# Second layer's first projection: the norms under its blocks, values before queries, rotations one pair behind

**Profile.** The page is one execution under the profiler, slowest core; times in us unless marked ns, Lnnn a source line. Parts: engine busy times, 40 slices in busy tenths (PEclk is TensorE's granted clock), DMA queues, the critical chain, the costliest instruction groups (busy, mean ns, idle before and its releaser), DMA issues.

```text
span 1846.2 us, 36814 instructions
## 1 busy us (share of the span) xinstructions
PE 1669.4 (90%) x14881; PEld 1334.5 (72%) x14881; DVE 956.5 (52%) x1734; ACT 741.0 (40%) x1394; POOL 170.8 (9%) x270
## 2 busy tenths in 40 slices
PE   6888799896888888999998999999998799989997
PEld 6675578695666665876675887888776656779997
DVE  5643653476623224264756555245435555578584
ACT  6231434353211124225755333233326325565454
POOL 0010010004000001001422000000011002210000
PEclk9999999898999999999998999999998899989998
DMA  6598677669699996221011222222221310335552
GB/s 247 175 247 296 218 259 246 222 219 263 224 407 407 397 372 255 80 80 47 1 47 58 92 91 92 96 98 91 84 99 63 99 56 1 115 125 184 172 183 69
DMA packets 84849, 303.60 MB, mean 164 GB/s; under 512 B 10128, under 2 KB 12176, under 8 KB 84560
## 3 DMA queue, kind: packets, MB, share of 16 engines
q1 hardware_dynamic: 80576, 290.49, 45.0%
q0 software_dynamic: 2736, 7.35, 1.7%
q10 hardware_dynamic: 1376, 3.47, 0.5%
HBM read 347.14 MB, written 3.15 MB: 190 GB/s over the span
## 4 chain that ended last, share of the span: by engine, by line
PE 77%; DVE 11%; issue 4%; ACT 4%; DMA 3%; ACTq 0%; POOL 0%; SPq 0%; DVEq 0%
PE bank L946 50%; PE bank L891 14%; PE bank L1421 4%; DMA ring<-wall 3%; PE bank L1456 3%; PE bank L1441 3%; PE bank L970 2%; DVE w_lo L2115 2%; ACT w_hi L1647 1%; DVE BIG L2737 1%; PE bank L1433 1%; PE bank L1477 1%; DVE SV L2166 0%; DVE BIG L2409 0%; DVE BIG L2335 0%
## 5 line engine op out<-in xcount | busy, mean ns | idle before, releaser
L946 PE MATMUL bank<-BIG_f32r,w_hi 128*128 128x256 f32 (+1 forms) x2208 | 549.3, 339 | 24.9 <-DVE BIG_f32r L2130 16.1
L2115 DVE TENSOR_TENSOR w_lo<-ring,w_hi 128x1024 fp32r<-128x1024 f32 x260 | 322.7, 1250 | 331.4 <-ACT w_hi L1647 330.0
L946 PEld LDWEIGHTS bank<-BIG_f32r,w_hi 128*128 128x128 f32 x2208 | 380.6, 191 | 75.0 <-issue 26.8
L946 PE MATMUL bank<-BIG_f32r,w_lo 128*128 128x256 f32 (+1 forms) x1136 | 385.7, 339 | 0.0
L1647 ACT ACTIVATE w_hi<-ring 128x1024 fp32r<-128x1024 f32 x260 | 271.4, 1054 | 228.8 <-PE bank L946 158.4
L946 PE MATMUL bank<-AR_f32r,w_hi 128*128 128x256 f32 (+1 forms) x1066 | 270.6, 332 | 16.8 <-issue 9.4
L946 PEld LDWEIGHTS bank<-BIG_f32r,w_lo 128*128 128x128 f32 x1136 | 217.4, 191 | 25.0 <-issue 0.2
L946 PEld LDWEIGHTS bank<-AR_f32r,w_hi 128*128 128x128 f32 x1066 | 187.0, 193 | 38.0 <-issue 10.0
L946 PE MATMUL bank<-AR_f32r,w_lo 128*128 128x256 f32 (+1 forms) x448 | 148.1, 331 | 0.0
L946 PE MATMUL bank<-lnst_f32r,w_hi 128*128 128x256 f32 x318 | 99.6, 313 | 29.3 <-DVE w_lo L2115 25.6
L946 PE MATMUL bank<-XC_f32r,w_lo 128*128 128x256 f32 x424 | 125.4, 296 | 0.0
(11 more groups left out here) (361 smaller groups left out, 2224.2 us busy)
## 6 DMA issues: line engine op xcount, KB each, us to landing
ring<-wall SPq DMA_DIRECT2D x454, 512.0 KB, 4.5
BIG<-wall SPq DMA_DIRECT2D x92, 512.0 KB, 9.3
w_extra<-wall ACTq DMA_DIRECT2D x15, 2048.0 KB
w_extra<-wall ACTq DMA_DIRECT2D x15, 1024.0 KB
BIG<-t_rows POOLq DMA_DIRECT2D x16, 128.0 KB, 13.8
AR<-na_rows POOLq DMA_DIRECT2D x32, 64.0 KB, 7.3
w_extra<-wall SPq DMA_DIRECT2D x1, 2048.0 KB
na_rows<-rpb_pad POOLq DMA_DIRECT2D x1, 1792.0 KB, 32.3
```

Of the source, the lines that this page charges most:

```text
L946: ins = nc.tensor.matmul(o, l, r, start=start and n == 0, stop=stop and n == 2, **kw)
L2115: V.tensor_tensor(w_lo[:, i % SPLIT_RING, :], ring[:, t % RING, :], w_hi[:, i % SPLIT_RING, :].bitcast(F32), ALU.subtract).then_inc(w_spli ...
```

**Timings so far.**

| | before |
|---|---|
| median of 3 runs | 1846.22 us (1844.24 to 1850.81) |
| the profiled execution's own time | 1847.99 us |
| its span | 1846.2 us |
| PE busy | 1669.4 us (90%) |
| DVE busy | 956.5 us (52%) |
| ACT busy | 741.0 us (40%) |
| POOL busy | 170.8 us (9%) |
| mean granted TensorE clock | 0.959 |
| PE's share of the chain that ended last | 77% |
| DMA traffic | 303.60 MB, mean 164 GB/s |

**Computes.**

```python
def _odd_mixer(h, hc, w_in, cq_gain, ckv_gain, w_uq, w_ukv, w_out, need_ctx):
    def compress(t):
        c_q, c_kv, k_r = jnp.split(t @ w_in, (MLA_Q_LORA, MLA_Q_LORA + MLA_KV_LORA), axis=-1)   # (768, 1024)
        return _rms_norm_2(c_q, cq_gain), _rms_norm_2(c_kv, ckv_gain), k_r
    ...
    c_q, c_kv, k_r = compress(h)
    cc_q, cc_kv, kc_r = compress(hc)
    q_nope, q_rope = up_q(c_q)                         # 768 -> 16 heads x (64 + 32)
    q = jnp.concatenate([q_nope, _rope(q_rope, cos, sin)], axis=-1)
    k, v = up_kv(c_kv, _rope(k_r, cos, sin))           # 256 -> 16 heads x (64 + 64)
    kc, vc = up_kv(cc_kv, kc_r)
    y = _merge_heads(_dense_attention(q[:, :, None], k, v, kc, vc, MLA_SCALE)[:, :, 0]) @ w_out
```

**Change tried.**

- The weight stream has the two value tiles ahead of the query tiles and the two key tiles behind them (`l1uv`, `l1uk` in place of `l1ukv`); the host packs them in this order.
- TensorE: the key-value sums stand ahead of block 5 and the rotated key ahead of block 6. After each of the blocks 5 to 8 one query square is summed (`cq_square`), the fifth right behind, the sixth after the first value bank. The values follow, then the query projection, with the rotation of each pair one pair behind.
- ScalarE squares block by block. It feeds three split tiles of the query weights behind the ninth block, evicts the first value bank, takes the query root, evicts two more, makes the six high parts, and evicts the other five.
- VectorE norms the key-value part and rotates the key among its weight splits. The scratch of the key's rotation moves from `tq1` to `lnst`. Each pair's rotation follows the weight splits up to a given tile.

```diff
@@ -155,7 +155,7 @@
 def stream_plan():
     order = [("moe", 6 * (EXPERTS - 1))]
     order += [("l0in", 18), ("l0out", 8), ("l0upA", 24), ("l0downA", HF), ("l0upB", 20), ("l0downB", HF)]
-    order += [("l1in", 9), ("l1uq", 12), ("l1ukv", 4), ("l1out", 8), ("l1upA", 24), ("l1downA", HF), ("l1upB", 20),
+    order += [("l1in", 9), ("l1uv", 2), ("l1uq", 12), ("l1uk", 2), ("l1out", 8), ("l1upA", 24), ("l1downA", HF), ("l1upB", 20),
               ("l1downB", HF)]
     early = {item: t for t, item in enumerate(early_stream())}
     assert len(early) == len(IN_BLOCKS) + 4 * KC + 2 * ADA // P + 2 * KC
@@ -676,9 +676,11 @@
                 add(("l0g", j), ("l0v", j))
             add(*[("l0down", half, m) for m in range(KC)])
         add(("mean", "d"), ("var", "d"), ("rs", "d"))
-        add(*[("l1in", m) for m in range(9)], "cqms", "ckvms1")
-        add("krope", *[("uq", m) for m in range(8)], *[("qrope", m) for m in range(8)])
+        add(*[("l1in", m) for m in range(5)], "ckvms1", "cqms", ("l1in", 5), "krope", *[("l1in", m) for m in range(6, 9)])
         add(*[("v1", t, hf) for hf in range(2) for t in range(4)])
+        add(("uq", 0))
+        for m in range(1, 9):
+            add(*[("uq", n) for n in (m,) if n < 8], ("qrope", m - 1))
         add(*att_order("att3"))
         add(*[("l1out", m) for m in range(KC)], ("mean", "e"), ("var", "e"), ("rs", "e"))
         for half, chunks in enumerate((range(UP_A), range(UP_A, FF))):
@@ -1553,23 +1555,44 @@
 
             x = in_split(512)
             split_pair([("l1in", 0), ("l1in", 1)], "l1in", 0, x, [open_(("l1in", n)) for n in range(2)], 2 * KC)
+            def cq_square(k):
+
+                pe.wait_ge(sem("cq_sq"), k + 1)
+                mm(ps[job["cqms"][0]][:, 0:S], c_("ones"), sq1[:, k, 0:S], k == 0, k == 5, "cqms" if k == 5 else None)
+
             for n in range(2, 9):
+                if n == 5:
+                    b = open_("ckvms1")
+                    pe.wait_ge(sem("ckv_sq"), 1)
+                    for k in range(2):
+                        mm(b, c_("ones"), sq1[:, 6 + k, :], k == 0, k == 1, "ckvms1" if k == 1 else None)
+                    open_("cqms")
+                if n == 6:
+                    b = open_("krope")
+                    evacuated(pe, ("l1in", 2))
+                    mm(b[64:96, 0:S], c_("rot")[64:96, 64:96], kr1[64:96, 0:S], done="krope")
                 b = open_(("l1in", n))
                 w = 512 if n < 3 else S
                 split_linear(("l1in", n), "l1in", n * KC, KC, [q[:, :, 0:w] for q in x], b[:, 0:w])
-            b = open_("cqms")
-            pe.wait_ge(sem("cq_sq"), 1)
-            for k in range(6):
-                mm(b[:, 0:S], c_("ones"), sq1[:, k, 0:S], k == 0, k == 5, "cqms" if k == 5 else None)
-            b = open_("ckvms1")
-            for k in range(2):
-                mm(b, c_("ones"), sq1[:, 6 + k, :], k == 0, k == 1, "ckvms1" if k == 1 else None)
-            b = open_("krope")
-            evacuated(pe, ("l1in", 2))
-            mm(b[64:96, 0:S], c_("rot")[64:96, 64:96], kr1[64:96, 0:S], done="krope")
-            for m in range(8):
-                b = open_(("uq", m))
-                for q in range(2):
+                if n >= 5:
+                    cq_square(n - 5)
+            cq_square(4)
+
+            uv = hold("l1uv", 0, 2)
+            held_last()
+            pe.wait_ge(sem("ckv_normed1"), 2)
+            for hf in range(2):
+                for t in range(4):
+                    b = open_(("v1", t, hf))
+                    for k in range(2):
+                        mm(b, ckv1[:, k, t * P:(t + 1) * P],
+                           uv[k][:, hf * 512:(hf + 1) * 512], k == 0, k == 1,
+                           ("v1", t, hf) if k else None)
+                    if t == 0 and hf == 0:
+                        cq_square(5)
+            for m in range(9):
+                b = open_(("uq", m)) if m < 8 else None
+                for q in range(2 if m < 8 else 0):
                     for k in range(6):
                         n = (2 * m + q) * 6 + k
                         if n < 6:
@@ -1577,20 +1600,12 @@
                         split_product(b[:, q * S:(q + 1) * S], tile("l1uq", n // BLOCKS), n % BLOCKS, cq_hi[:, k, :],
                                       cq_lo[:, k, :], k == 0, k == 5,
                                       bank_ready[job[("uq", m)][0]] if q and k == 5 else None)
-            for m in range(8):
-                b = open_(("qrope", m))
-                evacuated(pe, ("uq", m))
-                mm(b[0:96, :], c_("rot")[0:96, 0:96], q1[0:96, 2 * m:2 * m + 2, :].rearrange("p a b -> p (a b)"),
-                   done=("qrope", m))
-            pe.wait_ge(sem("ckv_normed1"), 2)
-            ukv = hold("l1ukv", 0, 4)
-            for hf in range(2):
-                for t in range(4):
-                    b = open_(("v1", t, hf))
-                    for k in range(2):
-                        mm(b, ckv1[:, k, t * P:(t + 1) * P],
-                           ukv[k][:, hf * 512:(hf + 1) * 512], k == 0, k == 1,
-                           ("v1", t, hf) if k else None)
+                if m:
+                    b = open_(("qrope", m - 1))
+                    evacuated(pe, ("uq", m - 1))
+                    mm(b[0:96, :], c_("rot")[0:96, 0:96], q1[0:96, 2 * m - 2:2 * m, :].rearrange("p a b -> p (a b)"),
+                       done=("qrope", m - 1))
+            uk = hold("l1uk", 0, 2)
             pe.wait_ge(sem("q1_roped"), 8)
             pe.wait_ge(sem("kr_placed"), 4)
 
@@ -1598,7 +1613,7 @@
                 for t in range(4):
                     evacuated(pe, ("v1", t, hf))
             held_last()
-            attention("att3", ukv)
+            attention("att3", uk)
             for m in range(KC):
                 b = open_(("l1out", m))
                 split_linear(("l1out", m), "l1out", m * KC, KC, (y1_hi, y1_lo), b[:, 0:S],
@@ -2077,23 +2092,37 @@
                 else:
                     o, src = cq1[:, n - 3, :], b[:, 0:S]
                 frees(f(o, src, ACT.Copy), ("l1in", n))
-            for n in range(9):
-                evacuated(act, ("l1in", n))
-            f(sq1[:, 0:6, 0:S], cq1, ACT.Square)
-            tell(f(sq1[:, 6:8, :], ckv1, ACT.Square), "cq_sq")
-            act.wait_ge(sem("cq_ms"), 2)
-            f(lnst[:, 0, 0:S], lnst[:, 0, 0:S], ACT.Sqrt)
-            tell(f(lnst[:, 1, :], lnst[:, 1, :], ACT.Sqrt), "cq_rms")
+                if n == 1 or n > 2:
+                    evacuated(act, ("l1in", n))
+                if n == 1:
+                    evacuated(act, ("l1in", 0))
+                    tell(f(sq1[:, 6:8, :], ckv1, ACT.Square), "ckv_sq")
+                elif n > 2:
+                    tell(f(sq1[:, n - 3, 0:S], cq1[:, n - 3, :], ACT.Square), "cq_sq")
+                if n == 5:
+                    act.wait_ge(sem("ckv_ms"), 1)
+                    tell(f(lnst[:, 1, :], lnst[:, 1, :], ACT.Sqrt), "ckv_rms")
+            feed("l1uq", 0)
+
+            def values(n):
+
+                t, hf = n % 4, n // 4
+                frees(f(V1[:, t, hf * 512:(hf + 1) * 512], bank(act, ("v1", t, hf))[:, :], ACT.Copy), ("v1", t, hf))
+
+            values(0)
+            act.wait_ge(sem("cq_ms"), 1)
+            tell(f(lnst[:, 0, 0:S], lnst[:, 0, 0:S], ACT.Sqrt), "cq_rms")
+            values(1)
+            values(2)
             for k in range(6):
                 act.wait_ge(sem("cq_normed"), k + 1)
                 tell(f(cq_hi[:, k, :], cq1[:, k, :], ACT.Copy), "cq_high")
+            for n in range(3, 8):
+                values(n)
             for m in range(8):
                 feed("l1uq", ((2 * m + 1) * 6 + 5) // BLOCKS)
                 frees(f(q1[0:96, 2 * m:2 * m + 2, :], bank(act, ("uq", m))[0:96, :].rearrange("p (a b) -> p a b", a=2),
                         ACT.Copy, scale=MLA_SCALE), ("uq", m))
-            for hf in range(2):
-                for t in range(4):
-                    frees(f(V1[:, t, hf * 512:(hf + 1) * 512], bank(act, ("v1", t, hf))[:, :], ACT.Copy), ("v1", t, hf))
             attention("att3", y1_hi)
             gated(lambda m: ("l1out", m), 1, S)
             feed("l1upA", 0)
@@ -2818,37 +2847,41 @@
             layer_norm("d")
             dve.wait_ge(sem("x_new"), 3 * KC)
 
+            feed("l1in", 5)
+            b = bank(dve, "ckvms1")
+            frees(V.tensor_scalar(lnst[:, 1, :], b[:, :], 1.0 / 256, 1e-6, ALU.mult, ALU.add), "ckvms1")
+            evacuated(dve, "ckvms1")
+            step(V.tensor_copy(SV[0:1, 57:58], lnst[0:1, 1, 0:1]), "ckv_ms")
+            feed("l1in", 6)
+            dve.wait_ge(sem("ckv_rms"), 1)
+            step(V.reciprocal(lnst[:, 1, :], lnst[:, 1, :]))
+            for k in range(2):
+                tell(V.scalar_tensor_tensor(ckv1[:, k, :], ckv1[:, k, :], p_("ckv_gain")[:, k:k + 1], lnst[:, 1, :],
+                                            ALU.mult, ALU.mult), "ckv_normed1")
+            kr = slice(64, 96)
+            b = bank(dve, "krope")
```

(33 more changed lines are left out.)

**Effect.** The edit hardly moved the run time (-0.42%).

| | before | changed |
|---|---|---|
| median, 20 runs each | 1850.39 us (1843.97 to 1856.17) | 1841.35 us (1834.9 to 1849.79) |
| ratio to before | 1 | 0.9958, 95% interval 0.9946 to 0.9969 |
| span of the profiled execution | 1846.2 us | 1842.1 us |
| PE busy | 1669.4 us (90%) | 1675.2 us (91%) |
| mean granted TensorE clock | 0.959 | 0.956 |

By the ratio the gain is 7.8 us (0.0042 x 1850.39), between 5.7 and 10.0. The kernel before, over 20 runs, lies 4.2 us above the median of its first three, 1846.22 us. The spans alone tell less than the ratio: the first matmul of the nine blocks, ahead of which TensorE's program is the same, starts at 1401.11 us before and at 1404.30 us changed, and between 1400.42 and 1408.51 us over the eight traces of this study.

The account below looks back on a forecast made before the run. TensorE's own stream was taken to bound the kernel except in two pauses. Gains of 11 us (first pause) and 3 us (clock), less 1.8 us (last wait), sum to 12.2 us: 1834.2 us, range 1830.5 to 1839.5.

Parts of the forecast that it names:

- The first pause: Between first projection and query projection: values fill TensorE's 12.50 us of idleness, leaving about 1.5, so 11 us gained.
- the third value bank: In the first pause: it is the query sums' bank, freed late by VectorE, about 1.5 us of stall.
- the split of the query part: Behind the last block: about 11 us until the first split query block, hidden under 13.7 us of values.
- The clock given back there: Around the first pause: the low clock mostly vanishes, sums and early query matmuls giving back about 1.5 us each.
- The last wait: Ahead of the first keys: last pair's rotation now at the end, 2.8 us idle where 0.97 was, 1.8 lost.
- The other side: Remaining 409 us: TensorE without rest gets a 4% lower clock, costing 16 us, ending at 1850; slower overall 0.01.
- The direction: Whole kernel time: faster by over 0.3% at 0.93, within 0.3% at 0.06, slower by over 0.3% at 0.01.

**Why the prediction was wrong.**

**The main cause of the outcome.** The kernel became 7.8 us faster (ratio 0.9958, 95% interval 0.9946 to 0.9969), where 12.2 us were forecast. The gain comes from TensorE's pause between the first projection and the queries: 12.50 us of idleness became 1.20, and what ran slowly around it runs at full clock; from the first block to the first keys this is 11.98 us. Against it stands a wait that the change lengthened: TensorE idles 3.52 us ahead of the first keys, not 0.97, its granted clock falls to 0.50, and the attention's start takes 12.58 us, not 8.93. With that wait filled by matmuls on unused data, nothing else changed, the start took 8.95 us again: so by the traces 3.6 us of the forecast gain went to the clock behind the new wait. The filled kernel's ratio, 0.9942 (0.9921 to 0.9962), points the same way, but its interval overlaps that of the change.

**The first pause, forecast 11 us: right.** 12.50 - 1.20 = 11.30. The mechanism foreseen was also found: the third value bank waits 1.20 us for VectorE to free the query sums' bank (forecast 1.5), behind three weight splits of 3.50 us, and the rest of the norm chain is hidden under the values; its last step, the split of the query part, begins 10.7 us behind the last block (forecast about 11). With the norms alone moved, and the values left where they were, 5.92 us of idleness stayed and 6.9 of the 8.3 us were gained by the attention's first transposes.

**The clock given back there, forecast 3 us: right in kind, too small.** The sums of squares took 6.58 us for 4.7 us of work, which gives 1.9 where 1.5 was put down from the same two numbers; the queries took 36.60 us and now 8.63 + 6 x 4.32 = 34.55, which gives 2.05. Together 3.9.

**The last wait, forecast as a loss of 1.8 us: wrong, the step that failed.** It cost 6.2 us (2.5 of longer wait and 3.65 of clock). The forecast counted one rotation of VectorE behind the last of the eight query banks. There are two, since the rotation matmul of the seventh pair of heads also stands behind the eighth pair's projection: VectorE idles 3.12 us and then runs 4.3 us. TensorE's idleness grew by 2.5 us (3.52 for 0.97), not by 1.8.

**In the same step, what the wait does to the clock was put at nothing.** The term was in hand: the low clock in and behind the first pause was counted as regained, while the same charge for the new wait was not made. It measured 3.65 us in one trace and 3.14 in a second one of the same kernel, half of the time that TensorE then worked at the lower level. In the sum: 11.3 + 3.9 - 2.5 - 3.65 = 9.1 us, against 8.33 read from the traces; of the 0.8 us between them the blocks themselves (36.49 us for 36.30) and the values (14.0 us for 13.75) account for 0.4, and the rest was not traced. The Trainium skill (TensorE: Matmul & The Clock Gate, Part 1: The HAM clock gate) says that the clock depends on how busy TensorE has been, and that the monitor runs free, so that equal kernels show unequal slow stretches. The two traces of the changed kernel agree in small: the clock fell 2.3 and 3.0 us after TensorE had stopped, and the costs lie 0.5 us apart. In the kernel before, with its last wait drawn out to 3.41 us, the clock fell only 8.6 and 8.3 us after TensorE had stopped, and the cost was 1.72 us both times; whether this is the monitor's phase or the work ahead of the wait was not settled.

**The other side, a clock 4% lower in all that follows for want of rest: did not happen.** The mean granted clock of the whole profiled execution was 0.956 (0.959 before), but from the first block to the end it is 0.95 in both traces. Behind the first keys the changed kernel's is 0.95 for 0.96, and there the lower clock stands behind the lengthened wait, not behind unbroken work.

**The time itself.** The range of 1830.5 to 1839.5 us started from 1846.22 us, the median of the first three runs of the kernel before. Over 20 runs that kernel lies at 1850.39, 4.2 us higher. A gain of 12.2 us from there would be 1838.2; measured was 1841.35. So of the 7.2 us between the forecast of 1834.2 and the measured time, 4.0 come from the base and 3.2 from the gain (4.4 by the ratio: the medians differ by 9.0 us where the ratio gives 7.8). Taken from the first base, the measured gain would have ended at 1837.2 to 1838.4, inside the range, so it was the base that carried the time out of it. That the gain was overestimated does not depend on this, as 12.2 us lies outside 5.7 to 10.0. The direction, forecast at 0.93, was right.

**What to carry to other kernels.**

When work is moved to fill a pause, ask what it covered where it stood. Here the values had hidden eight rotation chains of VectorE; with the rotations left in one batch, filling the first pause gained nothing (by the first transposes 1.0 us behind the kernel before, in one trace), and pipelined one pair behind they still left two chains exposed at the end. Price a wait of TensorE by its length and by the clock behind it: at waits of about 3.5 us here the second was 1.7 to 3.7 us in four traces.

Count the pipeline's drain by what reaches the next engine, not by what the loop's lag says: "one pair behind" was two pairs of VectorE's work after TensorE's last projection. And the part of a change that needs no filling is often most of it: the norms under the blocks alone brought 6.9 of the 8.3 us by the traces. By the ratios it is 4.4 of 7.8 us, with wide intervals (0.7 to 8.1 and 5.7 to 10.0).

**What the runs showed of the hardware.**

- Four matmuls on unused data in a wait of 3.52 us kept the granted clock at 1.00 and saved 3.63 us, with the keys' start behind the last query bank unchanged (5.32 us for 5.36).
- The granted clock can fall after a wait is over. In the kernel before with 3.41 us of idleness the wait and the keys behind it ran at 1.00 and the next stretch at 0.76; in the changed kernel the clock fell within its 3.52 us (0.84) and the keys ran at 0.50. In a second trace of each it fell behind the wait and within it again; the reason was not found.
- What a low clock costs is half of TensorE's busy time under it: 7.46 us of work at 0.50 cost 3.65 us, 6.19 us cost 3.14, and 3.30 us cost 1.72 twice.
- A wait can be shorter than this and still lower the clock: in the kernel before TensorE idled 3.11 us ahead of the sums of squares, which then took 6.58 us for 4.7 us of work.
- The same program ahead of the change reached the first block between 1400.42 and 1408.51 us in eight traces. A gain of 8 us is no more than that spread, so single spans could not have shown it.
